# A hybrid decoder layer on eight cores: later requests, an earlier tile 1, turned rotary keys, and an end stage without its own block

## The chip, the cores and the metric

The kernel runs on the eight cores of one Trainium2 chip. No core sends data to another: each computes the keys of the whole prompt for itself, and its own eighth of the queries and outputs. The metric is the device time of the slowest core in microseconds (us). All names of engines are the profile's: TensorE (PE, its weight loads PEld), VectorE (DVE), ScalarE (ACT), GpSimd (POOL) and the queue of SyncE (SP), which issues nearly all DMAs.

## The reference

One layer on a prompt of 2048 tokens and on eight samples of four new tokens, each with 2048 cached ones, in float32. D_MODEL is 1024.

```python
h = rms_norm(x, norm_pre);  z = h @ w_in        # 256 + 128 + 32 + 256 + 512 + 1024 columns
c_q, c_kv, k_r, u_pool, u_conv, gate = split(z)
q = rms_norm(c_q) @ w_uq                        # 8 heads of 64 + 32 (rotary)
c_kv = rms_norm(c_kv);  k_r = rope(k_r)
s = (q_nope @ w_uk) @ c_kv.T + rope(q_rope) @ k_r.T     # causal; for samples also the paged cache
o_att = (softmax(s * scale) @ c_kv) @ w_uv      # per head, 64 wide
y_pool = pool_mix(u_pool)                       # trailing means over 2, 4, 8, 16 tokens, a map
y_conv = conv_module(u_conv)                    # GLU, depthwise width 31, LayerNorm, swish, a map
mixed = concat(o_att, y_pool, y_conv) * silu(gate)
out = x + rms_norm(mixed @ w_out, norm_post)    # and c_kv, k_r and the states are returned too
```

## The kernel before

Float32 products go through TensorE in three passes of a split (PASSES): a high part, rounded to the type fp32r, and the rest. ScalarE writes the high part (`tile_hi`, `mixed_hi`, the copy in `split_slab`), VectorE subtracts it for the low part (`tile_lo`, `mixed_lo`), and TensorE waits for the low part.

The **tile stage** (`stage1`) turns the prompt's 16 tiles of 128 tokens, and the core's four sample tokens as tile 0, into latents and rotary keys. A list `steps`, the same for all engines, sets the order: X is a tile's products, COPY, ADD and Z what is read of them, E1 to E6 and STORE follow a quad of four tiles at fixed lags. So each engine meets the work of several tiles in one fixed order, and a wait on one engine holds what stands behind it. SP issues the loads by the same list: tile p at the step where its place is free, the core's own tokens in four parts at OWN_LOADS, four weight slabs at SLAB_AT (into a ring that the key weights and some tiles used before, so each waits until a tile has been split), and the small tables (mask, page, row) three steps before SMALL_AT; the latents and keys of each quad are stored at STORE. E4 (`three_keys`, L513) writes a quad's rotary keys into the one buffer that the store of the quad before reads, and so waits on ScalarE until that store has landed. Ahead of the steps the key weights are scaled in eight blocks (L531, L614), tile 0 is split among them, and TensorE runs filler matmuls on a constant (`keep_clock`, L365).

The **projections** (`stage1b`) are a list `extras` of products, each with one of eight PSUM banks in turn: weight slabs (L682), query heads ("u", "a"), and for the sample the cached latents and rotary keys, gathered by POOL, turned by transposes ("dl", L917, and "dk", L920), then its scores ("ds"), softmax and values. The rotary queries are copied to other partitions by SP's DMAs (`moves`): 4 for the sample, 24 for the prompt.

The **attention** (`stage2`) runs eight items (strip, half of the heads): scores, exponentials, transposes of the probabilities (L1342), values (L1354), with the pooling and convolution branches as fillers; its last steps are V 7 0, VROWS, V 7 1 and the products PW (L1398).

The **end stage** (`stage3`) has a block of its own, which starts when every engine has ended the one before. TensorE multiplies the heads' latents by w_uv (L1610), two heads to a bank; VectorE gates them (L1667); the eight input blocks of `mixed` are split, and eight output blocks of 24 matmuls follow (L1621), one after the other; then squares, the norm, the residual and the stores.

## Time and profile before

| | us |
|---|---|
| median of 3 runs (lowest to highest) | 297.08 (296.06 to 298.82) |
| profiled execution | 296.57 |
| its span, core 4 (the slowest) | 295.0 |
| spans of cores 0 to 3 | 292.3, 294.1, 292.9, 293.9 |
| spans of cores 5 to 7 | 294.4, 294.5, 294.5 |

The span goes from a core's first to its last instruction. On core 4 PE is busy for 272.3 us (92%), DVE for 195.1, ACT for 143.4 and POOL for 54.5; 32.59 MB are moved. The tile stage ends at about 69 us, the projections at about 147, the attention at about 252, the output matmuls at 281. In timelines a row gives the start, the length, the engine, the line, what is written and read, how often, and in brackets how long the engine was idle before it and who ended that. Matmuls are pipelined: a row of several is about 0.2 us longer than the time they take from the next.

### The profile page before, as it was taken

What the parts mean: (1) busy time and instruction counts of PE and PEld (TensorE: products, weight loads), DVE (VectorE), ACT (ScalarE), POOL (GpSimd) and SP (SyncE); (2) the same over time, 40 slices, a digit from 0 to 9 for tenths busy, and PEclk for the clock granted to TensorE, in tenths of its full rate; (3) what the DMA queues carried; (4) which work ended last, traced back from release to release, by engine and by line L of the source; (5) the groups of instructions that cost most, each with busy time, mean ns of one, the idle gap of its engine ahead of it and who ended that gap; (6) DMA issues with size and microseconds to landing.
All of it is one profiled execution on the core that took longest, in us unless ns stands there. A gap on an engine that the chain in (4) does not pass through costs nothing. (4 is left out here: it accounts for less than half of the span.)

```text
span 295.0 us, 6065 instructions; the slowest of 8 cores (292.3 to 295.0 us)
## 1 busy us (share of the span) xinstructions
PE 272.3 (92%) x1826; PEld 241.4 (82%) x1826; DVE 195.1 (66%) x435; ACT 143.4 (49%) x325; POOL 54.5 (18%) x85
## 2 busy tenths in 40 slices
PE   7999899899999999999999999999999999799930
PEld 7999889899999978979957877787778888499930
DVE  1355788989726789665686686998897433456342
ACT  3444787788335416447164454553465524534200
POOL 1104060608844200000066000000000010012331
PEclk9999999999999999999999999999999999999975
DMA  5979778842795723557250000000000000193007
GB/s 140 303 207 298 232 225 218 256 118 84 205 315 191 199 71 74 129 131 206 73 146 0 3 1 0 2 0 3 0 0 1 2 1 2 27 267 137 2 24 121
DMA packets 21583, 32.59 MB, mean 110 GB/s; under 512 B 9452, under 2 KB 14704, under 8 KB 21424
## 3 DMA queue, kind: packets, MB, share of 16 engines
q1 hardware_dynamic: 20384, 30.43, 35.9%
q0 software_dynamic: 448, 1.31, 1.5%
q10 hardware_dynamic: 720, 0.46, 0.9%
q8 instruction: 16, 0.26, 0.4%
q14 instruction: 15, 0.12, 0.2%
HBM read 28.94 MB, written 2.47 MB: 106 GB/s over the span
## 5 line engine op out<-in xcount | busy, mean ns | idle before, releaser
L682 PE MATMUL ps<-xo,ws 128*128 128x260 f32 (+2 forms) x336 | 50.4, 306 | 0.2 <-DVE ws L670 0.2
L682 PEld LDWEIGHTS ps<-xo,ws 128*128 128x128 f32 x336 | 47.4, 188 | 1.2 <-issue 1.1
L391 PE MATMUL ps<-xT 128*128 128x256 f32 (+1 forms) x136 | 42.4, 312 | 3.0 <-DVE xT L565 3.0
L1354 PE MATMUL ps<-probT,lat 128*128 128x256 f32 x160 | 41.2, 383 | 1.6 <-DVE probT L1469 1.1
L392 PE MATMUL ps<-wkv,xT 128*128 128x320 f32 (+1 forms) x136 | 42.0, 310 | 0.0
L1354 PEld LDWEIGHTS ps<-probT,lat 128*128 128x128 f32 x160 | 27.8, 190 | 6.4 <-issue 3.9
L702 DVE TENSOR_REDUCE mx<-ps 128x1 f32<-128x512 f32 x40 | 27.1, 688 | 7.0 <-PE ps L696 3.7
L729 DVE SCALAR_TENSOR_TENSOR y<-aT,cols,y 128x320 f32<-128x320 f32 x60 | 29.8, 543 | 0.0
L390 PE MATMUL ps<-wkv,xT 128*128 128x160 f32 (+1 forms) x119 | 29.3, 246 | 0.3 <-DVE wkv L614 0.3
L391 PEld LDWEIGHTS ps<-xT 128*128 128x128 f32 (+1 forms) x136 | 24.8, 183 | 4.4 <-issue 4.2
L1417 ACT ACTIVATE probT<-ps 128x512 f32<-128x512 f32 x20 | 12.0, 598 | 32.0 <-PE ps L1342 32.0
L716 ACT ACTIVATE prob<-ps,nm 128x512 f32<-128x512 f32 x38 | 25.6, 689 | 2.6 <-DVE nm L711 2.6
L670 DVE TENSOR_TENSOR ws<-ring,ws 128x1024 fp32r<-128x1024 f32 x14 | 17.1, 1230 | 12.4 <-ACT ws L675 12.4
L392 PEld LDWEIGHTS ps<-wkv,xT 128*128 128x128 f32 (+1 forms) x136 | 25.2, 185 | 0.0
L1621 PEld LDWEIGHTS ps<-mixed,out_w 128*128 128x128 f32 x192 | 23.1, 188 | 0.4 <-issue 0.4
L1621 PE MATMUL ps<-mixed,out_w 128*128 128x260 f32 x192 | 23.3, 283 | 0.0
L1342 PE MATMUL ps<-ident,prob 128*128 128x128 f32 x160 | 22.8, 273 | 0.2 <-ACT prob L716 0.2
L1342 PEld LDWEIGHTS ps<-ident,prob 128*128 128x128 f32 x160 | 19.3, 141 | 3.7 <-issue 1.0
L390 PEld LDWEIGHTS ps<-wkv,xT 128*128 128x128 f32 (+1 forms) x119 | 21.7, 182 | 0.5 <-issue 0.5
L1469 DVE COPY probT<-ps 128x512 f32<-128x512 f32 x20 | 13.8, 690 | 11.2 <-PE ps L1342 11.1
L691 PE MATMUL ps<-latT,qa 128*128 128x512 f32 x40 | 17.8, 446 | 1.1 <-ACT own_place L716 0.7
L565 DVE TENSOR_TENSOR xT<-tile_place,xT 128x1024 fp32r<-128x1024 f32 (+1 forms) x13 | 15.0, 1155 | 4.9 <-ACT xT L472 4.8
(222 smaller groups left out, 490.3 us busy)
## 6 DMA issues: line engine op xcount, KB each, us to landing
ring<-in_slabs SPq DMA_DIRECT2D x24, 512.0 KB, 4.7
tile_place<-in_xT SPq DMA_DIRECT2D x12, 512.0 KB, 6.9
ring<-in_xT SPq DMA_DIRECT2D x4, 512.0 KB, 8.8
own_place<-in_xo SPq DMA_DIRECT2D x4, 388.0 KB, 7.6
xres<-in_xo SPq DMA_DIRECT2D x1, 1040.0 KB, 8.9
out_ckv_p<-lat SPq DMA_DIRECT2D x4, 256.0 KB
own_place<-in_w_uq SPq DMA_DIRECT2D x1, 1024.0 KB, 8.1
qst<-qr SPq DMA_DIRECT2D x24, 32.0 KB, 2.6
```

The costliest lines, as they stand in the source:

```text
L390: pe.matmul(z_of(p, 0), xT[:, p % 2, kc, 1, 0:rows], wkv[:, kc, 0, :], start=False, stop=False)
L391: pe.matmul(pairs, xT[:, p % 2, kc, 0, 0:rows], halves(p, kc), start=(kc == 0), stop=(kc == KC - 1))
L392: last = pe.matmul(both, xT[:, p % 2, kc, 0, 0:rows], wkv[:, kc, :, :].rearrange("p i n -> p (i n)"), start=(kc == 0), stop=(kc == KC - 1))
L670: eng.tensor_tensor(ws[place][:, 1, :, :], raw, f32(ws[place][:, 0, :, :]), ALU.subtract).then_inc(s["slab_lo"], 1)
L682: last = pe.matmul(out, w[:, pw, kc, :], x(px, kc), start=(kc == 0 and m == 0), stop=(kc == KC - 1 and m == 2))
L691: pe.matmul(bank[:, :], q_hi, k["latT"][:, 0, keys], start=True, stop=False)
L702: dve.reduce_max(dst, src, AXX).then_inc(k["mx_done"], 1)
L716: act.activation(dst, bank[:, :], ACT.Exp, bias=k["nm"][:, n, 1:2], accum_out=k["dsum"][:, n, j:j + 1]).then_inc(k["exp"], 1)
L729: dve.scalar_tensor_tensor(y[:, c, :, :], src, tap, y[:, c, :, :], ALU.mult, ALU.add).then_inc(k["conv"], 1)
L1342: last = pe.transpose(TB[fill_no[x] % 2][:, at:at + P], prob[:, (2 * i + e) % 4, kt * P:(kt + 1) * P], ident[:, :])
L1354: last = pe.matmul(OB[:, 0:2 * P], lat[:, kt, :], probT[:, fill_no[x] % 4, at:at + 2 * P], start=(kt == 0), stop=(kt == top))
L1621: last = pe.matmul(OB[m % 2][:, 0:NO], ws[m % SPLITS][:, pw, kc, :], mixed2[:, px, kc, :], start=(q == 0 and t == 0), stop=(q == KC - 1 an ...
```

## The change

- The loads of own tokens move from steps 1, 3, 5, 7 to 3, 5, 7, 9, those of the slabs from 8 to 11 to 10 to 13, and the small tables are loaded at step 11 and converted at step 14 (2 and 5 before).
- Tile 1 is split ahead of the steps: its high part by ScalarE before key weight block 4, its low part by VectorE before block 6. Of the filler matmuls, four stand in the middle of tile 0 and two behind it (six behind it before).
- The cache is read by another grouping, so that one transpose turns the rotary keys of four pages: four transposes into one bank and one copy to SBUF, instead of sixteen and four. The sample's rotary queries are needed on four groups of partitions, and POOL copies them (16 copies) in place of 4 DMAs.
- The end stage joins the block of the others. Heads 0 to 3 are multiplied by w_uv before PW (step UV), heads 4 to 7 after it; the input blocks are split as they come, the pooling ones in the last item; the order of the input blocks is another, and output blocks 0 and 1 are made in halves, in turn. ScalarE runs one small square first. The residual is loaded after slab 6, when the attention's transposes are done.

```diff
@@ -179,11 +179,11 @@
 
         XO_AT, WQ_AT = 6, PLACES - 2
 
-        SLAB_AT, OWN_LOADS = (8, 9, 10, 11), (1, 3, 5, 7)
-        SMALL_AT = 5
+        SLAB_AT, OWN_LOADS = (10, 11, 12, 13), (3, 5, 7, 9)
+        SMALL_AT = 14
 
         SUM_AT = (10, 11, 14, 15)
-        WARM_START, WARM_TILE = 16, 6
+        WARM_START, WARM_HALF, WARM_TILE = 16, 4, 2
         SPLIT_IN = {"OWN": (2, 3), "SPLIT": (2, 3), "POOL": (4,)}
 
...
                 for kc in range(KC):
                     if p == 0:
+                        if kc == KC // 2:
+                            keep_clock(WARM_HALF)
                         pe.wait_ge(s["wkv_lo"], kc + 1)
                     if kc:
...
             for kc in range(KC):
                 if kc == KC // 4:
                     tile_hi(0)
+                if kc == KC // 2:
+                    tile_hi(1)
                 act.wait_ge(wkv_ld[kc // (KC // 4)], 16)
                 act.activation(wkv[:, kc, 0, :], wkv_raw[:, kc, :], ACT.Copy, scale=cols_of(cols, "g_pre")[:, kc:kc + 1]).then_inc(s["wkv_hi"], 1)
             for step, n in steps:
                 if step == "X":
-                    if n:
+                    if n > 1:
                         tile_hi(n)
                     if n == SMALL_AT:
...
             for kc in range(KC):
                 if kc == KC // 4:
                     tile_lo(0)
+                if kc == 3 * KC // 4:
+                    tile_lo(1)
                 dve.wait_ge(wkv_ld[kc // (KC // 4)], 16)
                 dve.wait_ge(s["wkv_hi"], kc + 1)
                 dve.scalar_tensor_tensor(wkv[:, kc, 1, :], wkv_raw[:, kc, :], cols_of(cols, "g_pre")[:, kc:kc + 1], f32(wkv[:, kc, 0, :]), ALU.mult, ALU.subtract).then_inc(s["wkv_lo"], 1)
             for step, n in steps:
                 if step == "X":
-                    if n:
+                    if n > 1:
                         tile_lo(n)
...
-        lat_c, kr_c = (v.rearrange("p g (t n) -> p g t n", t=4) for v in (lat_rows, kr_rows))
-
-        krT_c, prob_d = sb("krT_c", [ROPE, 4, BANK]), sb("prob_d", [P, BANK])
+        lat_c = lat_rows.rearrange("p g (t n) -> p g t n", t=4)
+
...
-        extras += [("dl", 0), ("a", 0), ("a", 1), ("dk", 0), ("a", 2), ("a", 3), ("p", 1), ("dl", 1), ("a", 4), ("a", 5), ("dk", 1), ("a", 6), ("a", 7), ("g", 0)]
-        extras += [("dl", 2), ("dk", 2), ("dl", 3), ("dk", 3), ("g", 1), ("g", 2), ("ds", 0), ("dn", 0), ("g", 3), ("dm", 0), ("g", 4), ("g", 5)]
+        extras += [("dl", 0), ("a", 0), ("a", 1), ("a", 2), ("a", 3), ("p", 1), ("dl", 1), ("a", 4), ("a", 5), ("dk", 0), ("a", 6), ("a", 7), ("g", 0)]
+        extras += [("dl", 2), ("dl", 3), ("g", 1), ("g", 2), ("ds", 0), ("dn", 0), ("g", 3), ("dm", 0), ("g", 4), ("g", 5)]
...
-            for j in range(4):
-                moves.append((s["qr"], k["qrs"][:, j::4, :], qr[j * ROPE:(j + 1) * ROPE, :, OWN:NO], s["qrs_ld"]))
...
             pool.wait_ge(k["gather"], 16 * 8)
+
+            pool.wait_ge(s["qr"], 2)
+            for g in range(4):
+                for j in range(4):
+                    if g or j:
+                        pool.wait_ge(s["qrs_ld"], 4 * g + j)
+                    pool.tensor_copy(k["qrs"][g * ROPE:(g + 1) * ROPE, j::4, :], qr[j * ROPE:(j + 1) * ROPE, :, OWN:NO]).then_inc(s["qrs_ld"], 1)
...
-                        last = pe.transpose(out[:, j * P:(j + 1) * P], lat_c[:, n, j, :], ident[:, :])
+                        last = pe.transpose(out[:, j * P:(j + 1) * P], lat_c[:, j, n, :], ident[:, :])
                 elif kind == "dk":
+
                     for j in range(4):
-                        last = pe.transpose(out[0:ROPE, j * P:(j + 1) * P], kr_c[:, n, j, :], ident[:, :])
+                        last = pe.transpose(out[:, j * P:(j + 1) * P], kr_rows[:, j, :], ident[:, :])
                 elif kind == "ds":
                     pe.wait_ge(s["qhi"], HEADS)
                     for g in range(4):
                         landed(pe, ("dl", g))
                         pe.matmul(out[g * DR:(g + 1) * DR, :], q_lat, latT_c[:, g, :], start=True, stop=False)
-                    pe.wait_ge(s["qrs_ld"], 64)
+                    pe.wait_ge(s["qrs_ld"], 16)
+                    landed(pe, ("dk", 0))
                     for g in range(4):
-                        landed(pe, ("dk", g))
-                        last = pe.matmul(out[g * DR:(g + 1) * DR, :], q_rope, krT_c[:, g, :], start=False, stop=True)
+                        r = slice(g * DR, (g + 1) * DR)
+                        last = pe.matmul(out[r, :], q_rope[r, :], krT_c[r, :], start=False, stop=True)
                 elif kind == "dn":
                     pe.matmul(out[0:DR, 0:DEC], q_lat, k["latT_n"][:, :], start=True, stop=False)
-                    last = pe.matmul(out[0:DR, 0:DEC], q_rope, k["krT_n"][:, :], start=False, stop=True)
+                    last = pe.matmul(out[0:DR, 0:DEC], q_rope[0:ROPE, :], k["krT_n"][:, :], start=False, stop=True)
                 elif kind == "dp":
                     pe.wait_ge(s["exp"], 2)
                     for b4 in range(4):
...
-                    frees(dve.tensor_copy(krT_c[:, n, :], bank[0:ROPE, :]), x)
+                    frees(dve.tensor_copy(krT_c[:, :], bank[:, :]), x)
...
+BLOCKS = (4, 5, 0, 1, 6, 7, 2, 3)
+def head_values(pe, k, bank, hp):
+    for e in range(2):
+        h = 2 * hp + e
+        last = pe.matmul(bank[e * VDIM:(e + 1) * VDIM, 0:NO], k["w_uv"][:, h * VDIM:(h + 1) * VDIM], k["olat"][:, h, :], start=True, stop=True)
+    last.then_inc(k["uv"], 1)
+def gate_heads(dve, k, bank, hp):
+    dve.wait_ge(k["uv"], hp + 1)
+    dve.tensor_tensor(k["mixed"][:, hp, :], bank[:, 0:NO], k["gates"][:, hp, :], ALU.mult).then_inc(k["mix"], 1)
+def mixed_hi(act, k, q):
+    act.activation(k["mixed2"][:, 0, BLOCKS[q], :], k["mixed"][:, BLOCKS[q], :], ACT.Copy).then_inc(k["mix_hi"], 1)
+def mixed_lo(dve, k, q):
+    kc = BLOCKS[q]
+    dve.wait_ge(k["mix_hi"], q + 1)
+    dve.tensor_tensor(k["mixed2"][:, 1, kc, :], k["mixed"][:, kc, :], f32(k["mixed2"][:, 0, kc, :]), ALU.subtract).then_inc(k["mix_lo"], 1)
 def stage2(nc, a, k, block):
...
-                     ("V", 6, 1): [("VAR", 0)], ("V", 7, 0): [("VROWS", 0)], ("V", 7, 1): [("PW", 0), ("PW", 1)]}
+                     ("V", 6, 1): [("VAR", 0)], ("V", 7, 0): [("VROWS", 0)], ("V", 7, 1): [("UV", 0), ("UV", 1), ("PW", 0), ("PW", 1)]}
...
+        pool_mixed, conv_mixed = (s["m_free"], m_no[("PL", 1)] + 1), m_no[("PW", 0)]
+        k["all_turned"], k["items_out"] = (s["tb_done"], len(fills)), (s["ob_free"], len(items))
...
+                elif step[0] == "UV":
+                    pe.wait_ge(k["olat_in"], 1)
+                    pe.wait_ge(s["ob_free"], len(items) - 1)
+                    pe.wait_ge(s["exp"], len(units))
+                    head_values(pe, k, SB[2 + step[1]], step[1])
...
-            for step in order:
+            for step in order + [("HEADS", 2), ("HEADS", 3)]:
+                if step[0] == "HEADS":
+                    act.wait_ge(k["mix"], step[1] + 1)
+                    mixed_hi(act, k, 4 + step[1])
...
+                    if step == ("V", 7, 0):
+                        act.wait_ge(*pool_mixed)
+                        for q in (0, 1):
+                            mixed_hi(act, k, q)
...
+                elif step[0] == "UV":
+                    act.wait_ge(k["mix"], step[1] + 1)
+                    mixed_hi(act, k, 2 + step[1])
+                elif step[0] == "PW":
+                    act.wait_ge(s["m_free"], conv_mixed + step[1] + 1)
+                    mixed_hi(act, k, 4 + step[1])
...
+                    if step == ("V", 7, 0):
+                        for q in (0, 1):
+                            mixed_lo(dve, k, q)
...
+                elif step[0] == "UV":
+                    gate_heads(dve, k, SB[2 + step[1]], step[1])
+                    if step[1]:
+                        for q in (2, 3):
+                            mixed_lo(dve, k, q)
...
         ps = k["ps"]
-        UB, OB, SS, RB = ps[0:2], ps[2:4], ps[4], ps[5]
+        ps = ps[k["s_bank"]:] + ps[:k["s_bank"]]
+        UB, OB, SS, RB = {2: ps[1], 3: ps[6]}, ps[4:6], ps[6], ps[7]
...
-        with nc.Block() as block:
...
+        @block.sync
+        def _(sp):
+            for m in range(SLOTS, KC):
+                sp.wait_ge(s["slab_lo"], m - SLOTS + 1)
+                sp.dma_start(ring[:, m % SLOTS, :, :], a["slabs"][S_OUT + m, :, :, :]).then_inc(k["slab_ld"][m % SLOTS], 16)
+                if m == KC - 2:
+                    sp.wait_ge(*k["all_turned"])
+                    sp.dma_start(xres[:, :, :], a["xo"][:, :, H0:NX]).then_inc(s["x_ld"], 16)
+            for m in DVE_BLOCKS:
...
+        def _(pe):
+            pe.wait_ge(*k["items_out"])
+            for hp in (2, 3):
+                head_values(pe, k, UB[hp], hp)
+            def block_products(m, qs):
+                for q in qs:
+                    if m == 0:
+                        pe.wait_ge(k["mix_lo"], q + 1)
+                    for t, (pw, px) in enumerate(PASSES):
+                        last = pe.matmul(OB[m % 2][:, 0:NO], ws[m % SPLITS][:, pw, BLOCKS[q], :], mixed2[:, px, BLOCKS[q], :], start=(q == 0 and t == 0), stop=(q == KC - 1 and t == 2))
+                if qs[-1] == KC - 1:
                     last.then_inc(s["out"], 1)
...
+            pe.wait_ge(s["slab_lo"], 2)
+            for qs in (range(0, HP), range(HP, KC)):
+                for m in (0, 1):
+                    block_products(m, qs)
+            for m in range(2, KC):
+                pe.wait_ge(s["slab_lo"], m + 1)
+                pe.wait_ge(s["copy"], m - 1)
+                block_products(m, range(KC))
...
+        @block.scalar
+        def _(act):
+            act.activation(warm[:, :], k["half"][:, :], ACT.Square)
...
+        def _(dve):
+            for q in (4, 5):
+                mixed_lo(dve, k, q)
+                gate_heads(dve, k, UB[q - 2], q - 2)
+            for q in (6, 7):
+                mixed_lo(dve, k, q)
...
+
+        with ExitStack() as operands:
+            k["mixed2"] = operands.enter_context(nc.sbuf_tensor("mixed2", [P, 2, KC, NO], F32R))
         stage2(nc, a, k, block)
+        stage3(nc, a, k, block)
         main.close()
-        stage3(nc, a, k)
```

## Rows read from the trace of the kernel before

**Rows 1.** By stretch: PE, PEld, DVE, ACT, POOL busy; clock, DMA share, GB/s.

```profile
14.00:69.00 55.00, 51.98 (x404) 50.53 (x403) 42.48 (x100) 37.97 (x97) 15.45 (x29) 1.00 0.74 220
...
69.00:147.00 78.00, 77.78 (x578) 71.56 (x576) 52.65 (x114) 36.43 (x77) 19.61 (x24) 1.00 0.54 153
...
281.00:295.00 14.00, 1.94 (x16) 1.58 (x14) 5.12 (x15) 0.39 (x1) 3.22 (x4) 0.63 0.45 77
```

**Rows 2.** Timeline, 1.9 to 14.1 us; last a DMA issue, us to landing.

```profile
1.98 6.75 PE L365 MATMUL ps<-avg 128*128 128x128 f32 x32 [1.98 <-POOL uT L317]
...
9.87 1.39 ACT L531 ACTIVATE wkv<-ring,cols 128x160 fp32r<-128x160 f32 x4 [3.28 <-DMA ring<-in_w_kv]
...
11.16 1.04 ACT L472 ACTIVATE xT<-tile_place 128x1024 fp32r<-128x1024 f32 x1
...
12.31 1.23 DVE L565 TENSOR_TENSOR xT<-tile_place,xT 128x1024 fp32r<-128x1024 f32 x1 [0.57 <-ACT xT L472]
...
12.58 1.72 PE L365 MATMUL ps<-avg 128*128 128x128 f32 x14
...
14.06 0.36 PE L391 MATMUL ps<-xT 128*128 128x256 f32 x1
...
tile_place<-in_xT SPq DMA_DIRECT2D x1, 512.0 KB, 7.3
```

**Rows 3.** Timeline, 27 to 31 us, ACT and PE.

```profile
27.21 0.63 ACT L539 ACTIVATE mask_b<-y 128x512 bf16<-128x512 f32 x1 [2.47 <-DMA row<-in_row]
...
30.95 0.35 PE L391 MATMUL ps<-xT 128*128 128x256 f32 x1 [1.11 <-DVE xT L565]
```

**Rows 4.** By stretch, as rows 1, 46 to 58 us.

```profile
46.00:50.00 4.00, 4.00 (x34) 4.00 (x33) 3.60 (x8) 3.18 (x10) 0.00 (x0) 1.00 0.98 288
...
50.00:54.00 4.00, 4.00 (x35) 4.00 (x34) 3.31 (x9) 3.12 (x8) 2.88 (x5) 1.00 0.97 252
...
54.00:58.00 4.00, 3.36 (x26) 3.10 (x25) 4.00 (x10) 2.28 (x8) 2.23 (x4) 1.00 0.93 270
```

**Rows 5.** Timeline, 51 to 62.3 us, SP, ACT and PE.

```profile
51.14 0.55 SPq L272 DMA_DIRECT2D out_krope_p<-kr  x1
...
58.38 1.17 ACT L513 ACTIVATE kr<-kr,y 128x96 f32<-128x96 f32 x4 [1.94 <-DMA out_krope_p<-kr]
...
59.64 1.05 ACT L472 ACTIVATE xT<-tile_place 128x1024 fp32r<-128x1024 f32 x1
...
62.16 0.35 PE L391 MATMUL ps<-xT 128*128 128x256 f32 x1 [0.50 <-DVE xT L565]
```

**Rows 6.** Timeline of core 3, ACT, at 57.8 us.

```profile
57.78 1.17 ACT L513 ACTIVATE kr<-kr,y 128x96 f32<-128x96 f32 x4 [1.89 <-DMA out_krope_p<-kr]
```

**Rows 7.** Timeline, PE, 119.4 to 120 us.

```profile
119.47 0.60 PE L920 MATMUL ps<-ident,tile_place 128*32 128x128 f32 x4
...
119.91 0.60 PE L917 MATMUL ps<-ident,tile_place 128*128 128x128 f32 x4
```

**Rows 8.** Timeline, 110 to 150 us: SP, PE and POOL.

```profile
110.44 1.47 SPq L857 DMA_DIRECT2D qrs<-qr  x2
...
126.65 1.06 PE L925 MATMUL ps<-own_place,qas 128*32 128x512 f32 x8
...
149.25 0.21 POOL L1302 COPY olat<-olat_d 128x32 f32<-128x32 f32 x1 [50.71 <-DVE olat_d L1129]
```

**Rows 9.** Timeline, 251 to 258 us, PE and DVE.

```profile
251.59 1.99 PE L1398 MATMUL ps<-ya,pw 128*128 128x260 f32 x8
...
254.45 1.10 PE L1610 MATMUL ps<-olat,w_uv 128*64 128x260 f32 x8 [0.86 <-PEq L1761]
...
255.22 0.43 DVE L1667 TENSOR_TENSOR mixed<-ps,gates 128x260 f32<-128x260 f32 x1 [1.10 <-PE ps L1610]
...
257.14 0.66 PE L1610 MATMUL ps<-olat,w_uv 128*64 128x260 f32 x4 [0.69 <-DVE mixed L1667]
...
257.73 2.53 PE L1621 MATMUL ps<-mixed,out_w 128*128 128x260 f32 x19
```

More of the change, by code:

```diff
@@ L952, in _ @@
                         for g in range(4):
-                            last = pe.matmul(out[g * DR:(g + 1) * DR, 0:P], probT_of[:, b4, g, :], lat_c[:, g, b4, :], start=(b4 == 0), stop=(b4 == 3 and g > 0))
+                            last = pe.matmul(out[g * DR:(g + 1) * DR, 0:P], probT_of[:, b4, g, :], lat_c[:, b4, g, :], start=(b4 == 0), stop=(b4 == 3 and g > 0))
                     landed(pe, ("dq", 0))
@@ L1574, in stage3 @@
         ps = k["ps"]
[L1575 removed]
+        ps = ps[k["s_bank"]:] + ps[:k["s_bank"]]
+        UB, OB, SS, RB = {2: ps[1], 3: ps[6]}, ps[4:6], ps[6], ps[7]
         ident = k["ident"]
[L1577 to L1578 removed]
+        sq_sum, warm = sb("sq_sum", [P, NO]), sb("warm", [P, 1])
+        s = {n: sem(n) for n in ("sq_sum", "pool_y", "out", "copy", "sq", "ss", "ve", "rs", "rows", "norm", "x_ld", "y", "stored")}
         s["slab_hi"], s["slab_lo"] = k["out_hi"], k["out_lo"]
@@ new lines, in _ @@
+        @block.tensor
+        def _(pe):
[9 more added lines that the diff above has]
+                if qs[-1] == KC - 1:
+                    last.then_inc(s["out"], 1)
+            pe.wait_ge(s["slab_lo"], 2)
[6 more added lines that the diff above has]
+                block_products(m, range(KC))
+            pe.wait_ge(s["sq_sum"], KC - 2)
+            for c, c0 in enumerate(CUTS):
+                pe.matmul(SS[:, c:c + 1], sq_sum[:, c0:c0 + P], ones[:, 0:1], start=(c == 0), stop=False)
+            pe.wait_ge(s["sq"], KC)
+            for c, c0 in enumerate(CUTS):
+                last = pe.matmul(SS[:, c:c + 1], sq[:, (KC - 1) % 2, c0:c0 + P], ones[:, 0:1], start=False, stop=(c == len(CUTS) - 1))
+            last.then_inc(s["ss"], 1)
+            pe.wait_ge(s["rs"], 1)
+            for c, c0 in enumerate(CUTS):
+                last = pe.transpose(RB[:, c0:c0 + P], rs[:, c:c + 1].broadcast_to([P, P]), ident[:, :])
+            last.then_inc(s["rows"], 1)
@@ new lines, in _ @@
+        @block.scalar
+        def _(act):
+            act.activation(warm[:, :], k["half"][:, :], ACT.Square)
+            for m in range(KC):
+                act.wait_ge(s["out"], m + 1)
+                if m >= 2:
+                    act.wait_ge(s["sq_sum"], max(m - 2, 1))
+                act.activation(sq[:, m % 2, :], OB[m % 2][:, 0:NO], ACT.Square, scale=D_MODEL ** -0.5).then_inc(s["sq"], 1)
+                if m + SPLITS < KC:
+                    split_slab(act, s, k, ws, slab_used, S_OUT + m + SPLITS, False, S_OUT)
+            for n, m in enumerate(POOL_BLOCKS):
+                act.wait_ge(s["pool_y"], n + 1)
+                act.dma_start(a["yT"][m * P:(m + 1) * P, :], oT[:, m, :]).then_inc(s["stored"], 16)
@@ new lines, in _, with scale @@
+        @block.vector
+        def _(dve):
[4 more added lines that the diff above has]
+                mixed_lo(dve, k, q)
+            for m in range(KC):
+                dve.wait_ge(s["sq"], m + 1)
+                dve.tensor_scalar(oT[:, m, :], OB[m % 2][:, 0:NO], cols_of(cols, "g_post")[:, m:m + 1], None, ALU.mult).then_inc(s["copy"], 1)
+                if m + SPLITS < KC:
+                    split_slab(dve, s, k, ws, slab_used, S_OUT + m + SPLITS, True, S_OUT)
+            dve.wait_ge(s["ss"], 1)
+            dve.tensor_scalar(ve[:, :], SS[:, 0:len(CUTS)], EPS, None, ALU.add).then_inc(s["ve"], 1)
+            dve.wait_ge(s["rows"], 1)
+            dve.wait_ge(s["copy"], KC)
+            dve.wait_ge(s["x_ld"], 16)
+            def scale(m):
+                dve.tensor_tensor(oT[:, m, :], oT[:, m, :], RB[:, 0:NO], ALU.mult).then_inc(s["norm"], 1)
+            for m in range(KC):
+                scale(m)
+                if m - 1 in DVE_BLOCKS:
+                    dve.wait_ge(s["norm"], m)
+                    dve.tensor_tensor(oT[:, m - 1, :], oT[:, m - 1, :], xres[:, m - 1, :], ALU.add).then_inc(s["y"], 1)
+            dve.wait_ge(s["norm"], KC)
+            dve.tensor_tensor(oT[:, KC - 1, :], oT[:, KC - 1, :], xres[:, KC - 1, :], ALU.add).then_inc(s["y"], 1)
@@ new lines, in _ @@
+        @block.gpsimd
+        def _(pool):
+            pool.wait_ge(s["sq"], 2)
+            pool.tensor_tensor(sq_sum[:, :], sq[:, 0, :], sq[:, 1, :], ALU.add).then_inc(s["sq_sum"], 1)
+            for m in range(2, KC - 1):
+                pool.wait_ge(s["sq"], m + 1)
+                pool.wait_ge(s["sq_sum"], m - 1)
+                pool.tensor_tensor(sq_sum[:, :], sq_sum[:, :], sq[:, m % 2, :], ALU.add).then_inc(s["sq_sum"], 1)
+            pool.wait_ge(s["ve"], 1)
+            pool.tensor_tensor(rs[:, :], ve[:, :], k["half"][:, :].broadcast_to([P, len(CUTS)]), ALU.pow).then_inc(s["rs"], 1)
+            pool.wait_ge(s["x_ld"], 16)
+            for m in POOL_BLOCKS:
+                pool.wait_ge(s["norm"], m + 1)
+                pool.tensor_tensor(oT[:, m, :], oT[:, m, :], xres[:, m, :], ALU.add).then_inc(s["pool_y"], 1)
```

124 lines of the change are left out of this document (12 added, 112 removed).

## The prediction

> **What bounds the kernel now.** I read the busy times by stage first. TensorE is busy 52.0 of 55 us in the tile stage and 77.8 of 78 in the projections, at a granted clock of 1.00, so the kernel ends when TensorE has done its list [rows 1]. The last 14 us hold few matmuls and the change leaves them alone. So an edit is worth one of three things: instructions taken off TensorE, an idle stretch of TensorE closed, or a new one opened. I then read each place that the change touches on the timeline, for what each engine waits for there.
>
> **Tile 1 among the weights.** Today ScalarE waits for the second half of the key weights and scales its four blocks from 9.87 in 1.39 us; VectorE turns tile 1's low half at 12.31 in 1.23 us; TensorE runs 14 filler instructions from 12.58 and begins tile 1 at 14.06. Tile 1's own data land 7.3 us after an issue at 2.0, at 9.3, and ScalarE converts them at 11.16 in 1.04 us [rows 2]. In the new order it does so first, from 9.4 to 10.4, so the four blocks run from 10.4 to 11.8. VectorE does blocks 4 and 5 (0.35 each) until 11.6, tile 1 until 12.8, then blocks 6 and 7 until 13.4. TensorE is in order: tile 0 can't end before block 7, whose four matmuls and filler (0.47) bring it to 14.1; four more filler instructions (1.72/14 = 0.12 each) make 14.5. Tile 1, though ready sooner, begins 0.5 us later: **+0.5**. The four fillers at the middle of tile 0 (1.0 us) run while block 4 is being scaled and cost nothing; without this cover they would cost that 1.0.
>
> **Masks requested later.** On core 4 ScalarE stands 2.47 us before L539 for the small tables, the next tile is late, and TensorE idles 1.11 us before tile 6 [rows 3]. With the conversion at tile 14 that wait goes: **-1.1** on cores like this one. Core 3, whose ScalarE doesn't stand there, gains nothing. The conversions (0.9 us) move to tile 14, in front of a wait that ScalarE has there anyway (next paragraph).
>
> **What the requests collide with.** Here the change costs. The own tokens move by two tiles. Ahead of them the masks' bytes are gone, so I count them as landed when tile 6's steps want them; if they come late, the first costs no more than the masks do there today, 1.1. But the masks (0.26 MB with their two small tables) now go out at tile 11 and slab 2 (0.52 MB) at tile 12, both ahead of the stores of the first quad's latents and keys. Between 46 and 58 us the DMA engines are 93 to 98% busy at 252 to 288 GB/s [rows 4]: whatever is put ahead of the store delays it. ScalarE waits for this very store: it was issued at 51.14, and L513 at 58.38 stood 1.94 us for it; tile 15's conversion follows at 59.64, and TensorE idles 0.50 us before tile 15 at 62.16 [rows 5]. The chain from the store to tile 15 has no slack left on core 4, and on core 3 the same wait is 1.89 us [rows 6]. So 0.79 MB at 270 GB/s, the mean of the three stretches: **+2.9**. Bounds: 2.7 at the fastest of the three, 3.6 at the tile stage's mean of 220 [rows 1]; and nothing, if the transfers that left 35 to 42 us free the queue sooner than I think (a rival). I take 2.9, the rate of the place itself. Slab 3 goes out behind tile 16 and is wanted only after tile 16, so it costs nothing.
> The Trainium skill, DMA: Bandwidth & Descriptors (Specifications), gives a ceiling of 435 GB/s for the fabric; by it, an estimate, the same bytes take 1.8 us and the time would be 294.0. The rows of this stretch are far below that rate at 93% busy or more, so I go by the rows.
>
> **Rotary keys turned together.** Sixteen transposes of 128 columns at L920 become four. Four of them stand at 119.47 and the next group starts at 119.91: 0.44 us for four, 0.11 each [rows 7]. TensorE has no idle time in the projections [rows 1], so twelve fewer give **-1.3**. Three copies on VectorE go with them, off the path. The four DMAs of the sample's rotary queries become 16 copies in a row on POOL, each behind a wait. Their price isn't in the trace: the nearest row is the copy L1302, 0.21 us for a larger tile; below it nothing, above it three times that with the wait, so 16 take up to 10 us, and I take 16 times 0.3, 5. POOL has stood idle for 50 us at that row. The queries are ready when their first DMA goes out now, 110.44, and the scores L925 start at 126.65, 125.3 without the transposes [rows 8]: hidden with 5 us to spare at the worst; every us beyond that would be one on the path. SP's queue gets four DMAs shorter.
>
> **One block, heads and output blocks interleaved.** Today, from the end of the values to the first output matmul, TensorE runs L1398 at 251.59, waits for the new block and for ScalarE's table load, runs eight instructions of L1610 at 254.45, and two more groups each behind a product of VectorE, 257.14 the last; L1621 starts at 257.73. In the new order none of this waits. The eight of L1610 take 1.10 with the 0.2 that the last one runs on, so 0.45 for four [rows 9]: heads 0 to 3 from 251.6 to 252.5 (they need only item 6, long done), the eight of L1398 (0.22 each, 1.8) to 254.3, heads 4 to 7 to 255.2. Output matmuls start at 255.2 instead of 257.73: **-2.5**. VectorE and ScalarE must keep ahead: by steps of 0.43 us (L1667) the halves of input blocks 0 and 1 are there at 254.5, of 6, 7, 2 and 3 at 255.9, 256.6, 257.3 and 257.9. TensorE wants the first four from 255.2 and, because output blocks 0 and 1 alternate, the last four only from 258.1: no wait, with 1 us to spare at the last. Without the alternation it would wait for about 2 us. The table load (1.28) now falls between the last half and the first square, wanted at 259.6. The conversions moved under the last item's values (0.84 us on each engine) lie in pauses of 2 us there. Slabs 4 to 6 are loaded while the DMA engines idle; the residual load moves ahead of them in time too. Bounds: -1.5 if one VectorE step is late, -3.2 if the first groups run without start-up.
>
> **Sum.** Core 4: +0.5 - 1.1 + 2.9 - 1.3 - 2.5 = -1.5, so 293.5 from 295.0. Core 3: 0.5 + 2.9 - 1.3 - 2.5 = -0.4, from 293.9 (the table above) also 293.5. The profiled execution took 296.57, 1.57 beyond its span; the forecast is **295.1**, 0.5% below it and 0.7% below the median of 297.08.
>
> **Rivals.**
> 1. *The store's wait doesn't grow*: the requests taken out of the tiles before leave the engines free sooner, and the added bytes fit. For it: even here the DMA engines are 2 to 7% free [rows 4], and two own parts and the masks have left earlier stretches. Against: tile 13's load goes out only when tile 10 is done, so nothing can start earlier. Without the 2.9, core 4 has 290.6 and core 3 290.6: **292.2**.
> 2. *Slower: TensorE's clock falls in the gap before tile 15.* That gap would be about 0.5 + 2.9 = 3.4 us, the longest inside the kernel. For it: at the end, with TensorE busy 1.94 of 14 us, the mean granted clock is 0.63, so it does drop when there is little to do [rows 1]; and at the start 32 fillers take 6.75 us, 0.21 each, against 0.12 later, which is the lower level, 1.2 GHz, and then 2.4 [rows 2]. Against: shorter gaps left it at 1.00. If tiles 15 and 16 run at half speed for as long as the fillers did, half of some 6.3 us is lost: **298.2**. [...]
> The Trainium skill, TensorE: Matmul & The Clock Gate (HAM oscillation), says that matmuls after a long enough wait for data start cold, at the halved clock; no stretch inside this trace shows it yet.
> 3. *The end stage waits as before*: VectorE's halves come later than counted and the alternation only moves the wait. Then the -2.5 is gone: **297.6**. Against: each step has its row, and the slack is 1 us.
>
> **Chances.** Forecast 0.47, rival 1 0.25, rival 2 0.18, rival 3 0.10. The range from 291.5 to 298.5 leaves out a tenth on each side; the forecast's own bounds are 294.2 to 296.8 (2.7 to 3.6 for the store, -1.5 to -3.2 for the end). One per cent, about what this kernel's measurement can tell from no change, is 3 us: under 294.1 lie rival 1 and a fifth of the forecast, 0.34; over 300 only a worse rival 2, 0.06; within, 0.60.
>
> **What would show it.** L539 without a wait at tile 5, and TensorE's tile 6 without 1.1 us of idle time. L513 before tile 15 starting some 2 to 3 us later against tile 14, with the key store as releaser; if that wait is 2 us or less, rival 1 holds. Granted clock 1.00 through tiles 15 and 16, or rival 2. L920 four times. From the first instruction after the values (L1398 now, L1610 then) to the first L1621 3.6 us instead of 6.1. The forecast is wrong if the store's wait stays as it is, or if the clock falls.

## The result, and the profile after

The changed kernel takes 299.16 us in the median of 21 executions (296.64 to 325.08), the kernel before 297.19 beside it: a ratio of 1.0057, with a 95% interval of 1.0033 to 1.0080. It is slower by 0.6%; the forecast was 295.1, the range 291.5 to 298.5. (On several chips one half of the cores ran at a lower clock in many executions of every kernel; those are left out of the ratios and times below, so some kernels have only one or two times or none, and no interval.) The profiled execution took 299.37.

Spans and granted clock of the changed kernel, by core (four of eight rows):

```profile
core 0: 295.4 us, clock 0.978
...
core 4: 295.3 us, clock 0.970
...
core 6: 296.5 us, clock 0.973
core 7: 296.4 us, clock 0.977
```

Core 6 is the slowest now. The granted clock, 0.980 to 0.985 in the profiled execution of the kernel before, is lower on all eight cores. Core 4 by stretch, with the columns of [rows 1]:

```profile
14.00:73.40 59.40, 54.98 (x408) 53.62 (x407) 42.80 (x101) 39.36 (x98) 17.88 (x34) 0.94 0.71 206
73.40:149.70 76.30, 76.08 (x564) 70.54 (x563) 50.39 (x110) 36.15 (x77) 22.60 (x34) 1.00 0.54 155
281.00:295.00 14.00, 2.93 (x21) 2.42 (x20) 5.12 (x15) 0.39 (x1) 3.23 (x4) 0.63 0.39 77
57.50:64.00 6.50, 3.48 (x25) 3.28 (x26) 3.11 (x8) 4.06 (x12) 0.00 (x0) 0.90 0.76 224
64.00:67.00 3.00, 3.00 (x14) 3.00 (x14) 3.00 (x8) 2.27 (x5) 0.00 (x0) 0.50 0.13 26
67.00:70.00 3.00, 3.00 (x16) 2.98 (x16) 1.40 (x3) 0.00 (x0) 1.46 (x2) 0.58 0.56 165
70.00:73.40 3.40, 3.40 (x30) 3.40 (x29) 2.47 (x7) 3.24 (x7) 2.27 (x7) 1.00 0.36 147
```

The tile stage is 4.2 us longer: its end moved from 69.17 to 73.38. From 64 to 70 us TensorE is busy throughout and yet gets 14 to 16 matmuls done in 3 us where it does 30 in the 3.4 us behind: its clock stands at 0.50 of 2.4 GHz, that is at 1.2, from 64 to 67 us and at 0.58 in the mean from 67 to 70. The projections are 1.5 us shorter. What stood at these places before is in [rows 2, 3, 5, 7 to 9]; the timeline of the changed kernel, core 4:

```profile
9.22 1.06 ACT L474 ACTIVATE xT<-tile_place 128x1024 fp32r<-128x1024 f32 x1 [2.11 <-DMA tile_place<-in_xT]
...
10.19 1.37 ACT L535 ACTIVATE wkv<-ring,cols 128x160 fp32r<-128x160 f32 x4
...
14.28 0.36 PE L393 MATMUL ps<-xT 128*128 128x256 f32 x1
...
50.71 0.87 SPq L272 DMA_DIRECT2D out_krope_p<-kr  x1
...
54.67 0.62 ACT L543 ACTIVATE mask_b<-y 128x512 bf16<-128x512 f32 x1
...
57.45 0.35 PE L393 MATMUL ps<-xT 128*128 128x256 f32 x1 [0.24 <-DVE xT L569]
59.94 1.17 ACT L515 ACTIVATE kr<-kr,y 128x96 f32<-128x96 f32 x4 [3.74 <-DMA out_krope_p<-kr]
...
61.20 1.04 ACT L474 ACTIVATE xT<-tile_place 128x1024 fp32r<-128x1024 f32 x1
...
63.72 0.55 PE L393 MATMUL ps<-xT 128*128 128x256 f32 x1 [3.02 <-DVE xT L569]
...
114.73 6.82 POOL L889 COPY qrs<-qr 32x8 f32<-32x8 f32 x16 [11.98 <-DVE qr L1078]
...
118.36 0.66 PE L932 MATMUL ps<-ident,tile_place 128*128 128x128 f32 x4
...
130.31 1.06 PE L942 MATMUL ps<-krT_c,qrs 32*32 32x512 f32 x8
...
254.33 1.10 PE L1168 MATMUL ps<-olat,w_uv 128*64 128x260 f32 x8
255.36 2.02 PE L1444 MATMUL ps<-ya,pw 128*128 128x260 f32 x8
257.31 1.10 PE L1168 MATMUL ps<-olat,w_uv 128*64 128x260 f32 x8
258.34 1.94 PE L1688 MATMUL ps<-mixed,out_w 128*128 128x260 f32 x14
```

The key store goes out at 50.71 (51.14 before), but ScalarE stands 3.74 us for it (1.94 in [rows 5]); tile 15's conversion follows at 61.20, and TensorE stands 3.02 us before tile 15 (0.50). That gap is 2.83 to 3.32 us on the eight cores, where it was 0 to 0.60.

Term by term on core 4, from the starts of instructions and the end of the span in the two traces (us):

| term | forecast | measured | read from |
|---|---|---|---|
| tile 1 among the weights | +0.5 | +0.2 | start of tile 2: 17.16, 17.39 |
| masks later | -1.1 | -1.2 | tile 2 to tile 14: 41.25, 40.06 |
| wait for the store | +2.9 | +2.5 | tile 14 to tile 15: 3.75, 6.27 |
| clock after that wait | 0 | +2.65 | tile 15 to first slab product: 7.01, 9.66 |
| rotary keys | -1.3 | -1.55 | first slab product to first scores: 77.82, 76.27 |
| end stage | -2.5 | -2.05 | first scores to first output matmul: 110.74, 108.69 |
| output, norm, stores | 0 | -0.3 | first output matmul to the end of the span: 37.3, 37.0 |
| time outside the span | 0 | +1.3 | 1.57 on core 4 before, 2.87 on core 6 after |

On core 6 the clock costs 1.5 (7.03 to 8.55), and the last stores land later: its stretch from the first output matmul on goes from 37.2 to 39.0. That makes it the slowest.

### The profile page after: what moved, and what is told of

It reads as the page before. It is cut to its first block, busy times and chain, and to the rows that moved or that the text cites. A ratio compares the mean times of both kernels' runs of the same rounds, so it can differ in the third digit from the quotient of the medians.

```text
span 296.4 us, 6051 instructions; the slowest of 8 cores (293.4 to 296.5 us)
## 1 busy us (share of the span) xinstructions
PE 271.2 (92%) x1814; PEld 241.2 (81%) x1814; DVE 193.4 (65%) x432; ACT 143.9 (49%) x326; POOL 60.3 (20%) x101
## 3 DMA queue, kind: packets, MB, share of 16 engines
q0 software_dynamic: 448, 1.31, 1.5%
## 4 chain that ended last, share of the span: by engine, by line
PE 71%; DVE 7%; ACT 6%; DMA 5%; issue 5%; SPq 1%; DVEq 0%; POOL 0%; ACTq 0%; POOLq 0%
PE ps L688 17%; PE ps L1400 8%; PE ps L1688 8%; PE ps L1388 4%; PE ps L393 4%; PE ps L394 4%; DMA out_krope_p<-kr 3%; PE ps L697 3%; PE ps L698 3%; PE ps L700 3%; PE ps L699 3%; PE ps L920 2%; DMA ring<-in_w_kv 2%; ACT prob L722 2%; PE ps L392 2%
## 5 line engine op out<-in xcount | busy, mean ns | idle before, releaser
L393 PE MATMUL ps<-xT 128*128 128x256 f32 (+1 forms) x136 | 43.2, 318 | 4.7 <-DVE xT L569 4.7
L394 PE MATMUL ps<-wkv,xT 128*128 128x320 f32 (+1 forms) x136 | 42.8, 315 | 0.0
L393 PEld LDWEIGHTS ps<-xT 128*128 128x128 f32 (+1 forms) x136 | 25.6, 188 | 6.0 <-issue 5.7
L394 PEld LDWEIGHTS ps<-wkv,xT 128*128 128x128 f32 (+1 forms) x136 | 25.8, 190 | 0.0
L392 PEld LDWEIGHTS ps<-wkv,xT 128*128 128x128 f32 (+1 forms) x119 | 22.4, 188 | 1.5 <-issue 1.5
```

Source lines behind the costliest of these rows:

```text
L392: pe.matmul(z_of(p, 0), xT[:, p % 2, kc, 1, 0:rows], wkv[:, kc, 0, :], start=False, stop=False)
L393: pe.matmul(pairs, xT[:, p % 2, kc, 0, 0:rows], halves(p, kc), start=(kc == 0), stop=(kc == KC - 1))
L394: last = pe.matmul(both, xT[:, p % 2, kc, 0, 0:rows], wkv[:, kc, :, :].rearrange("p i n -> p (i n)"), start=(kc == 0), stop=(kc == KC - 1))
```

## The experiments

Eight kernels take the wait, the clock and the smaller terms apart, two look for the best place of the requests, two at the time outside the span. "Gap" is TensorE's idle time before tile 15, "tile 15 on" the time from there to the first slab product, 7.0 us in the kernel before.

**Filler matmuls in the gap.** The changed kernel, with TensorE kept busy while it waits:

```diff
+                if p == 15:
+                    for _ in range(20):     # e9: 10
+                        pe.matmul(R[p % 2][:, 2 * P:3 * P], k["avg"][:, :], k["avg"][:, :], start=True, stop=True)
                 pe.wait_ge(s["x_lo"], p + 1)
```

> The changed kernel with 20 filler instructions on TensorE between tile 14 and its wait for tile 15, about 20 x 0.12 = 2.4 us of the 2.8 to 3.3 us that TensorE stands there; nothing that tile 15 waits for is touched. Theory (the gap costs twice, once as idle time and once through the clock): tile 15 starts where it did, 63 to 64 us, but the granted clock stays 1.00, and from tile 15's start to the first slab product it takes 7.0 us as in the kernel before, not 8.6 to 9.9: 1.6 to 2.8 us less, so 296.4 to 297.6. Rival (the slowdown is the wait alone, the clock fell for another reason): the clock falls in the same place, time unchanged at 299.

Core 1, timeline of PE:

```profile
60.58 4.62 PE L388 MATMUL ps<-avg 128*128 128x128 f32 x40
64.96 0.36 PE L397 MATMUL ps<-xT 128*128 128x256 f32 x1
```

and two stretches from tile 15's start on:

```profile
65.00:68.00 3.00, 3.00 (x26) 3.00 (x26) 3.00 (x7) 1.51 (x4) 0.00 (x0) 1.00 0.38 130
68.00:71.00 3.00, 3.00 (x27) 3.00 (x27) 2.09 (x6) 2.22 (x6) 2.23 (x3) 1.00 0.58 157
```

The clock stays at 1.00, on all eight cores, and tile 15 on takes 7.0 us. The fillers were mis-sized: one of these instructions makes two rows (x40 for 20), so it lasts 0.216 us and not 0.12, they took 4.3 us, and tile 15 began 1.2 us late. Even so the ratio to the kernel before is 0.9997 (0.9941 to 1.0054), where the changed kernel has 1.0057. Most of that gain has another source: in the trace the first slab product comes only 0.6 us sooner in the mean (71.8 for 72.4), while the time outside the span is 1.8 us and not 2.8 (see below). That the clock is a cost of its own is shown by the 7.0 us, where the changed kernel takes 8.5 to 10.0; the rival falls. Half as many:

> The changed kernel with 10 filler instructions, not 20, between tile 14 and the wait for tile 15. The run with 20 kept TensorE's clock but took 4.3 us for them (0.216 each, not the 0.12 it was planned with), longer than the gap, so tile 15 started 1.2 us late; 10 take 2.2 us and end 0.6 us or more before tile 15 is ready. Theory (the clock is a cost of its own): tile 15 starts at 63 to 64 us as in the changed kernel, from there to the first slab product 7.0 us on every core and not 8.5 to 10, the first slab product at 70.5 in the mean over the cores and not at 72.3: 1.6 to 2 us less, a ratio to the kernel before of 0.997 to 1.001. Rival (only the longest stretch without work counts, and 0.6 to 1.1 us of rest still lets the clock fall): 8.5 us and 299.

The start of tile 15 on core 0 and on core 6, from their timelines:

```profile
65.91 0.36 PE L397 MATMUL ps<-xT 128*128 128x256 f32 x1 [2.69 <-DVE xT L573]
...
64.76 0.36 PE L397 MATMUL ps<-xT 128*128 128x256 f32 x1 [1.27 <-DVE xT L573]
```

and the stretch behind it, core 0 and core 6:

```profile
66.00:69.00 3.00, 3.00 (x20) 3.00 (x21) 3.00 (x7) 2.47 (x6) 0.00 (x0) 0.77 0.19 30
...
65.00:68.00 3.00, 3.00 (x26) 3.00 (x26) 3.00 (x8) 2.32 (x5) 0.00 (x0) 1.00 0.28 22
```

In this execution the store came later than in the changed kernel's (ScalarE stood 4.94 us for it on core 0), so tile 15 started at 62.9 to 65.9. Seven cores rested 0.4 to 1.5 us behind the fillers, kept their clock and took 7.0 us from tile 15 on. Core 0 rested 2.69 us, lost it and took 8.6. The two times, 297.23 and 298.14, stand against a median of 299.11 (seven executions of the kernel before on that chip). The first slab product came at 71.6 in the mean, not at the 70.5 expected: tile 15 started 0.9 us later than in the changed kernel, 0.4 of it already there at tile 2, and core 0 lost 1.5.

**What lies ahead of the store.** Three kernels move requests of the changed kernel behind the first quad's key store:

```diff
-        SLAB_AT, OWN_LOADS = (10, 11, 12, 13), (3, 5, 7, 9)
-        SMALL_AT = 14
+        SLAB_AT, OWN_LOADS = (10, 11, 13, 14), (3, 5, 7, 9)   # e2 and e4
+        SMALL_AT = 16                                          # e3 and e4
```

> The changed kernel with slabs 2 and 3 requested at steps 13 and 14 and not 12 and 13, so slab 2 (0.52 MB) goes out behind the store of the first quad's keys; the masks stay ahead of it. Theory (bytes ahead of the store lengthen ScalarE's wait): 0.52 MB at 270 GB/s, 1.9 us, come off the wait, TensorE's gap before tile 15 falls from 3.0 to 1.1 us, the clock stays 1.00: 1.9 plus 1.6 to 2.8 us less, 294.5 to 295.7. Rival (the store is late for another reason, and the slab only changes places with it): gap 3 us, 299.

> The changed kernel with the masks and two small tables requested at step 13 and not 11, behind the first quad's key store, and converted at tile 16; slab 2 stays ahead of the store. Theory (bytes): 0.26 MB at 270 GB/s, 1.0 us, come off the gap, 2.0 us are left before tile 15. Whether the clock falls after a gap of 2.0 us is open: 298.2 if it does, 295.4 to 296.6 if it doesn't. Up to 0.9 us is lost if ScalarE's conversions at tile 16 hold up the tile after. Rival (the masks' small packets, not their bytes, hold up the store): the gap falls to 1 us or less, 294 to 295.

> The changed kernel with both moves: slab 2 at step 13 and slab 3 at step 14, masks at step 13, all behind the first quad's key store. Theory (bytes): nothing is added ahead of the store, the gap is back at 0 to 0.6 us, the clock stays 1.00, and the gains elsewhere are left over: 299.2 less 2.5 to 3.0 for the gap less 1.6 to 2.8 for the clock, 293.4 to 295.1, faster than the kernel before by 0.7 to 1.3%. Rival (own tokens, two tiles later, crowd this stretch as well): a gap of over 1 us is left, 296 or more.

The mean gap over the cores is 3.05 us in the changed kernel, 1.61 with slab 2 behind the store (0.68 to 2.60), 1.61 with the masks behind it (0.51 to 2.23), and 0.43 with both (0 to 1.18). So each move is worth 1.2 to 1.4 us, and together they give back nearly all that the change put there: the requests ahead of the store are the cause. That their bytes alone set the price isn't shown. The moves were expected to give 1.9 and 1.0, by size; the 0.26 MB of masks and tables cost as much as the 0.52 MB of the slab. By e3's rival, small packets, the gap would have fallen to 1 us or less; it fell to 1.61, between the two, and why the masks are as dear as the slab stays open. Each of these gaps is from one profiled execution. Times: e2 0.9946 (0.9916 to 0.9975), e3 1.0001 (0.9944 to 1.0058), e4 293.6 once, against a median of 297.68 beside it. Where cores of e2 and e3 still wait some 2 us, the clock falls on one and not on another. Tile 15's start on core 4 and on core 0 of e2, from their timelines:

```profile
62.80 0.36 PE L393 MATMUL ps<-xT 128*128 128x256 f32 x1 [2.06 <-DVE xT L569]
...
62.77 0.35 PE L393 MATMUL ps<-xT 128*128 128x256 f32 x1 [2.23 <-DVE xT L569]
```

and the same stretch of both, core 4 first:

```profile
62.90:65.90 3.00, 3.00 (x17) 3.00 (x18) 3.00 (x7) 2.46 (x6) 0.00 (x0) 0.64 0.49 67
...
62.90:65.90 3.00, 3.00 (x25) 3.00 (x26) 3.00 (x7) 2.43 (x6) 0.00 (x0) 1.00 0.61 112
```

**The same once more, and one slab further.** e5 is e4 again; e10 has `SLAB_AT` (10, 13, 14, 15).

> The kernel of the run before (slabs 2 and 3 and the masks behind the first quad's key store) once more, since it gave one time only, 293.6. Theory (with the gap closed, the projections' -1.5 and the end's -2.05 are what is left of the change): 293.6, 3.4 to 3.6 us under the kernel before, a ratio of 0.988. Rival (293.6 was a lucky run): 295 or more.

> The kernel with slabs 2 and 3 and the masks behind the first quad's key store, and slab 1 too (step 13; slabs 2 and 3 at 14 and 15). Theory (bytes ahead of the store): another 0.52 MB less ahead of it, 1.2 to 1.4 us by what the two moves gave so far, so no core has a gap before tile 15 where up to 1.3 us were left, and the time is 0.3 to 0.8 us under the version with two moves: a ratio to the kernel before of 0.984 to 0.988. Rival (the slabs are now late for the products of own tokens after tile 16): TensorE waits at the first slab product, 295 or more.

e5 has no gap on any core (tile 15's row on core 7 is below) and 294.93, 0.987 of the median of the kernel before on that chip (298.89, five executions). e10 has none either, and 0.9878 (0.9834 to 0.9922): faster than both kernels, but not measurably better than two moves. Its projections take 76.4 us on four cores and up to 77.4 on others (76.27 in the changed kernel), so a part of what the third move could give is lost there: on core 4 TensorE waits 0.51 us for VectorE and 0.30 us for ScalarE before transposes of the keys, on core 0 it doesn't. Tile 15 in e5, core 7, and these two waits in e10, core 4:

```profile
61.24 0.28 PE L393 MATMUL ps<-xT 128*128 128x256 f32 x1
...
79.49 0.63 PE L442 MATMUL ps<-ident,lat 128*128 128x128 f32 x4 [0.51 <-DVE krst L610]
80.41 0.61 PE L446 MATMUL ps<-ident,kr 128*96 128x128 f32 x4 [0.30 <-ACT kr L515]
```

With e4's requests the gap isn't always closed: in e7, which has them too, it is 0.25 to 1.31 us.

**The requests alone**, in the kernel before:

```diff
-        SLAB_AT, OWN_LOADS = (8, 9, 10, 11), (1, 3, 5, 7)
-        SMALL_AT = 5
+        SLAB_AT, OWN_LOADS = (10, 11, 12, 13), (3, 5, 7, 9)
+        SMALL_AT = 14
```

> The kernel before with nothing changed but the three request times: own tokens at steps 3, 5, 7, 9, slabs at 10 to 13, masks requested at step 11 and converted at tile 14. Theory (the requests are the whole loss): TensorE stands about 3 us before tile 15, its clock falls there on most cores, and the first slab product starts 3.5 to 4.5 us later than in the kernel before (68.2 in the mean over cores): 300.5 to 301.5, slower by 1.1 to 1.5%. Rival (the loss comes from the new order of the tiles or of the end and the requests only add to it): 298 to 299.

Core 6, the worst, by its timeline:

```profile
61.43 1.17 ACT L513 ACTIVATE kr<-kr,y 128x96 f32<-128x96 f32 x4 [5.40 <-DMA out_krope_p<-kr]
...
65.21 0.55 PE L391 MATMUL ps<-xT 128*128 128x256 f32 x1 [4.66 <-DVE xT L565]
```

and by stretch:

```profile
65.30:68.30 3.00, 3.00 (x14) 3.00 (x14) 3.00 (x7) 2.47 (x6) 0.00 (x0) 0.50 0.13 27
```

The gap is 2.66 to 4.66 us, the clock falls on six cores, and the first slab product starts at 72.4 in the mean, 4.3 us later than in the kernel before (68.2). The times are 301.20 and 302.04, against a median of 298.89 of the kernel before on that chip: 2.3 to 3.2 us more, a little under the 3.3 to 4.3 expected (over 297.2). The changed kernel loses as much there, 4.2 us in the mean (72.4), so its loss in the tile stage is in these three lists.

**Tile 1 back, and no alternation**, both on e4's kernel: tile 1 is split after all key weights again with six fillers behind tile 0; and the output blocks 0 and 1 run one after the other:

```diff
-            for qs in (range(0, HP), range(HP, KC)):
-                for m in (0, 1):
-                    block_products(m, qs)
+            for m in (0, 1):
+                block_products(m, range(KC))
```

> The kernel with both moves behind the store, and tile 1 back where it was: converted after all the key weights on ScalarE, its low half after them on VectorE, six filler instructions behind tile 0 and none in its middle. Theory (tile 1 among the weights loses a little): in the traces so far tile 2 starts at 17.14 us in the mean over the cores of the changed kernel and at 16.92 in the kernel before, so 0.2 us sooner here; the prediction's term says 0.5 sooner. Both are under what the times can show; the start of tile 2 over eight cores decides. Rival (it gains, by a few filler instructions): tile 2 starts later than 17.1.

> The kernel with both moves behind the store, and output blocks 0 and 1 one after the other, all eight input blocks of 0 first. The prediction's step says that TensorE then waits about 2 us for the last halves of the input blocks: 2 us more between the first and the last output matmul. Theory from the trace of the changed kernel: the halves of input blocks 6, 7, 2 and 3 are done 0.06, 0.75, 1.45 and 2.12 us after the first output matmul starts, and would be wanted 1.46, 1.8, 2.2 and 2.6 us after it, so nothing waits and the time stays, 293.6.

Tile 2 starts at 17.73 in the mean of e6 (16.34 to 19.37) and at 17.78 in e5 on the same chip (16.57 to 20.54): the landing of tile 1's data spreads by more than the edit is worth, so its sign stays open. (The kernel before has 17.04 in the mean over its cores, not the 16.92 of the expectation.) Its times are 295.08 and 295.29. e7 has no time to compare, but its trace shows the stage on core 0 (lines of PE, 253 to 280 us; the last columns are busy time, mean ns and idle time):

```profile
L1688 PE MATMUL ps<-mixed,out_w 128*128 128x260 f32 x192 | 23.4, 283 | 0.0
```

The same row stands in the changed kernel, with no idle time either. The alternation takes no wait away.

**The time outside the span.** In each of the 68 executions of the kernel before that ran beside the experiments the time is 1.5 to 1.7 us above the longest span. In the changed kernel it is 2.8 in the median (1.9 to 3.4), and 2.9 to 3.0 in e2 to e6 and in e10; yet it is 1.8 in e1 and e9, which have more instructions on TensorE (and in four of five executions of e7, which has not). The DMA view of core 0 (span 295.4) from 295.4 to 300 us has in its 40 slices one packet, of the queue that fetches instructions:

```profile
GB/s 0 0 0 0 0 0 0 0 0 0 0 0 0 0 0 0 0 0 0 0 142 0 0 0 0 0 0 0 0 0 0 0 0 0 0 0 0 0 0 0
...
q8 instruction: 1, 0.02, 1.4%
```

So 16 KB are fetched in the 21st slice, 2.3 us after the core's last instruction. In the kernel before that queue's last fetch on core 0 lies between 270 and 283 us:

```profile
q8 instruction: 1, 0.02, 0.4%
```

Ten filler instructions behind TensorE's last transposes, where nothing waits for them, lengthen its program:

```diff
             last.then_inc(s["rows"], 1)
+            for _ in range(10):
+                pe.matmul(SS[:, 2 * P:3 * P], k["avg"][:, :], k["avg"][:, :], start=True, stop=True)
```

> The changed kernel with 10 filler instructions on TensorE behind its last transposes, some 10 us before the end, in a bank that nobody reads: no engine waits for them. The times outside the span differ: 1.5 to 1.7 us in every execution of the kernel before, 2.8 in the median of the changed one, and in its trace the last 16 KB of TensorE's instructions are fetched 2.3 us after the last instruction of core 0, in the kernel before some 17 us before the end; with fillers before tile 15 (two runs) it was 1.8 us again. Theory (the end of TensorE's program lies in a piece that is fetched only when the program is over): with ten more instructions the fetch comes before the end of the span, the time outside it falls to 1.8 us, 1.0 to 1.2 us less in all: the span as in the changed kernel, a ratio to the kernel before of 1.002. Rival (what made it short was the gap filled before tile 15): 2.8 us stay, ratio 1.0057.

> The kernel with three slabs and the masks behind the first quad's key store, and the same 10 filler instructions behind TensorE's last transposes. Theory: its span stays (292.9 in the median, of the slowest core) and the time outside it falls from 3.0 to 1.8 us: 294.7, a ratio to the kernel before of 0.982 to 0.986 where 0.988 was measured without. Rival: 295.9, 0.988.

The time outside the span falls to 1.7 to 1.9 us in all 18 executions. The changed kernel comes to 1.0029 (1.0009 to 1.0050), from 1.0057 (1.0033 to 1.0080) without the fillers and on another set of executions. These intervals overlap, but the 1.0 us outside the span is clear by itself, and the whole loss was 1.7. On core 0 the fetch now comes at 286.0, before the end at 290.9, as expected; on five other cores it still comes 0.9 to 1.4 us after the end. So the time and the fetch move together. The other traces agree: in e1, e7, e8 and e9, with 1.5 to 1.9 us outside the span, that queue's last fetch comes 10 to 22 us before the end on every core; in e2 to e6 and e10, with 2.3 to 3.1 us, it comes 1.7 to 2.4 us behind the end on half of the cores or more. But what the end waits for is not in the trace, and e7 shows that the length of the program alone doesn't decide. The best version, e12, takes 293.27, 0.9868 (0.9840 to 0.9895); that is told apart neither from e10's 0.9878 without the fillers (the rival) nor from the 0.982 to 0.986 expected. All its cores are alike:

```profile
core 0: 290.8 us, clock 0.988
core 1: 290.0 us, clock 0.987
...
core 6: 290.4 us, clock 0.987
core 7: 290.3 us, clock 0.985
```

## Why the prediction was wrong

**What bounds the kernel** was read rightly: TensorE's list sets the end, and each term shows as a shift of it.

**The step that failed** is the clock behind the new wait: the forecast's sum has it at nothing, where it cost 1.5 to 2.9 us. The prediction had the gap (0.5 + 2.9 = 3.4 us; measured 2.8 to 3.3), and it had the mechanism, as rival 2, and then gave it 0.18 because "shorter gaps left it at 1.00". That reason doesn't carry so far: from the first matmul to the last output matmul, the longest gap in that trace was 1.31 us (core 6, in tile 0), and nothing there lay between it and 3.4. At the end of that trace the clock even fell within a wait of 1.43 us, behind matmuls of one column (core 3 of the kernel before; first the wait, then two stretches with the columns of [rows 1]):

```profile
283.40 0.87 PE L1633 MATMUL ps<-ident,rs 128*128 128x128 f32 x3 [1.43 <-POOL rs L1705]
...
282.00:283.00 1.00, 0.00 (x0) 0.00 (x0) 0.16 (x1) 0.00 (x0) 0.61 (x1) 1.00 0.00 0
283.00:284.00 1.00, 0.60 (x3) 0.50 (x3) 0.00 (x0) 0.00 (x0) 0.25 (x1) 0.58 0.00 0
```

A share of 0.58 means that the clock fell before the wait ended, at about 283.2. Over the 14 traces (both kernels and the twelve runs, eight cores each) the clock fell on no core with a gap before tile 15 of up to 1.63 us (80 cores), on 7 of 13 from 1.91 to 2.74, and on all 19 from 2.83 on. So with the wait that the forecast itself names, rival 2 was the likelier case. Rival 2's price was about right for the worst cores and too high for most: half of 6.3 us, 3.1, where six cores lost 1.5 and the other two 2.65 and 2.9. The Trainium skill, TensorE: Matmul & The Clock Gate (HAM oscillation), which the prediction names, says that matmuls after a long wait for data start at the halved clock; this trace agrees, 0.50 from 64 to 67 us behind a wait of 3.0 us.

**A term that was missing** is the 1.57 us outside the span, which the sum carried over as a constant, without a reason. It grew by 1.3 in the profiled execution and by 1.2 in the medians (1.6 to 2.8). With it at 1.6 the median would have been about 298.0, as in e11, inside the range, and within 1% of before either way.

**The wait for the store** was right in place, releaser and nearly in size: 2.5 on core 4, under its lower bound of 2.7, and 2.9 in the mean over the cores (2.3 to 3.5). But it was priced by bytes, 0.79 MB at one rate, and by the runs above masks and slab share it evenly; that the sum fits so well is in part luck. Rival 1 (the wait doesn't grow) fell.

**Tile 1** was sized too high, +0.5 for +0.2 on core 4, and is inconclusive over the cores. The working has a slip there: 13.4 and 0.47 make 13.9, not 14.1, so with the fillers about 14.35; tile 1 began at 14.28. **The masks**' -1.1 came in full: tile 6 starts without a wait at 29.89. Own tokens cost nothing, as counted. **Rotary keys** gave -1.55 for -1.3 (e8, which keeps the old ones, has 77.8 us for that stretch, as before); the 16 copies took 6.8 us for the 5 taken, and at 121.6 they were done 8.7 us before the scores that need them (L942, 130.31). **The end stage** gave -2.05 for -2.5: from the first heads to the first output matmul 4.0 us, not 3.6, since each of the three groups ahead starts 0.1 us or so later than by its own length. VectorE's halves came in time, so rival 3 fell; but they come in time without the alternation too, so "it would wait for about 2 us" was wrong. Without it, by the times in the changed kernel's trace, TensorE would have wanted the fifth input block 1.5 us after its first output matmul, and VectorE had it ready after 0.06.

**The stores** at the end cost 1.7 us more on core 6; the prediction has these last 14 us as left alone by the change. From the transposes of the norm to the end, with the same instructions, cores took 9.1 to 13.6 us over all traces of the new end stage, 11.5 in the mean, and 9.5 to 11.7 with the old, 10.6 in the mean. So some 0.9 us was lost there too; why is open and was not tried.

## What to carry to other kernels

A wait that a change adds to TensorE is paid twice if the clock falls behind it: look in the trace for the longest gap that left the clock at 1.00, and treat anything well beyond it as unknown, not as safe. Where such a wait can't go, a few filler matmuls in it can keep the clock: a rest of up to 1.48 us behind them left it at 1.00 here, one of 2.69 us did not, and fillers that last longer than the wait delay the work by as much. And a request moved behind others must be placed against the store or load that a later wait depends on: two such lines moved the first slab product from 72.4 us to 67.7 and 68.0 here (e4 and e5, means over the cores).
